# GpSimd adds slabs and squares ahead of the matmuls with ones in a hybrid decoder layer

### Which function is being tuned?

```python
def layer(x, hist_a, hist_b, ...):
    h = rmsnorm(x, g_mix)                                  # "n1"
    z = jnp.einsum('btd,dc->btc', h, w_in)
    b_gate, c_gate, v, glu_val, glu_gate = jnp.split(z, 5, axis=-1)
    conv_a, new_a = causal_dwconv(c_gate * v, hist_a, conv_a_w)         # width 3
    y_a = b_gate * conv_a
    u_b = glu_val * jax.nn.sigmoid(glu_gate)
    conv_b, new_b = causal_dwconv(u_b, hist_b, conv_b_w)                # width 31
    y_b = jax.nn.silu(layernorm(conv_b + conv_b_bias, ln_b_g, ln_b_b))
    x = x + jnp.einsum('btc,cd->btd', jnp.concatenate([y_a, y_b], axis=-1), w_out)
    h2 = rmsnorm(x, g_ffn)                                 # "n2"
    f = jax.nn.silu(jnp.einsum('btd,df->btf', h2, w_gate)) * jnp.einsum('btd,df->btf', h2, w_up)
    x = x + jnp.einsum('btf,fd->btd', f, w_down)
    return x, new_a, new_b                                 # and a final rmsnorm, "fin"
# layernorm: (x - mean) * rsqrt(mean((x - mean)^2) + eps) * g + b, over 512 channels
```

### What does the change do?

For each layer-norm block GpSimd adds the four slabs into `lnm` (which lies where `bcm` lies) and the four squares into the last one's tile, and TensorE does one matmul with ones on each. ScalarE makes the squares among its copies of the last two C/V slabs, two after each copy. TensorE takes each block's statistics after the first B unit of a slab instead of ahead of it, and VectorE's order follows. In the first norm of the second group GpSimd adds squares in pairs, and TensorE does one matmul for each pair.

```diff
@@ TensorE
-                begin = 6 if summed else 0
+                paired = which == "n1" and g > 0
+                begin = 6 if summed else (1 if paired else 0)
                 for dc in range(max(first, begin), last + 1):
-                    if summed and dc == 6:
+                    if paired and dc % 2 == 0:
+                        continue
+                    if paired:
+                        w.wait_ge(*after("pair", g, dc, bi))
+                    elif summed and dc == 6:
                         w.wait_ge(*after("sum", g, which, 6, bi))
...
-                for j in range(4):
-                    w.wait_ge(*after("cb_in", g, j))
-                    mm = e.matmul(ps[:, p1, 0:n1 - n0], ones[:, :], cbT[:, j, n0:n1], start=(j == 0), stop=(j == 3))
-                mm.then_inc(sem["mm_ln"], hit("mm_ln", ("ln1", g, bi)))
-                for j in range(4):
-                    w.wait_ge(*after("lnsq", g, bi, j))
-                    e.matmul(ps[:, p2, 0:n1 - n0], ones[:, :], sq[:, sq_of.get((g, "ln", j, bi), 0), 0:n1 - n0], start=(j == 0), stop=(j == 3)).then_inc(
-                        sem["mm_ln"], hit("mm_ln", ("ln2", g, bi, j)))
+                w.wait_ge(*after("lnmsum", g, bi, 3))
+                e.matmul(ps[:, p1, 0:n1 - n0], ones[:, :], lnm[:, n0:n1], start=True, stop=True).then_inc(
+                    sem["mm_ln"], hit("mm_ln", ("ln1", g, bi)))
+                w.wait_ge(*after("lnsum", g, bi, 3))
+                e.matmul(ps[:, p2, 0:n1 - n0], ones[:, :], sq[:, sq_of.get((g, "ln", 3, bi), 0), 0:n1 - n0], start=True, stop=True).then_inc(
+                    sem["mm_ln"], hit("mm_ln", ("ln2", g, bi)))
...
                 for j in range(4):
-                    if j < NB:
-                        ln_stats(g, j)
                     for bi in range(NB):
                         unit(slab_b(g, j // 2), j % 2, 8, hs, g, "b", (g, j), bi, "ya", h1, free=(j % 2 == 1 and bi == NB - 1))
+                        if bi == 0 and j < NB:
+                            ln_stats(g, j)
@@ ScalarE
                         e.activation(tmp[:, t, 0:n1 - n0], ps[:, bank_of["c", g, j, bi], 0:n1 - n0], AF.Copy).then_inc(
                             sem["c_copied"], hit("c_copied", ("ccopy", g, j, bi)))
+                        if j >= 2:
+                            for n in range(2 * (NB * (j - 2) + bi), 2 * (NB * (j - 2) + bi) + 2):
+                                ln_square(g, n % NB, n // NB)
...
                 for bi in range(NB):
-                    for j in range(4):
-                        ln_square(g, bi, j)
                     ln_mean(g, bi)
@@ VectorE
-                ln_var(g, 0)
-                for bi in range(NB):
-                    gate_a(g, 0, bi)
...
+                for j in range(3):
+                    gate_a(g, j, 0)
+                    ln_var(g, j)
+                    if j == 2:
+                        for k in range(1, 4):
+                            ln_apply(g, 0, k)
+                    for bi in range(1, NB):
+                        gate_a(g, j, bi)
+                    if j == 1:
+                        ln_apply(g, 0, 0)
@@ GpSimd
+            def add_pair(g, dc, bi):
+                n0, n1 = GROUPS[g][3][bi]
+                mine = sq[:, sq_of[g, "n1", dc, bi], 0:n1 - n0]
+                w.wait_ge(*after("sq", g, "n1", dc, bi))
+                e.tensor_tensor(mine, sq[:, sq_of[g, "n1", dc - 1, bi], 0:n1 - n0], mine, ALU.add).then_inc(
+                    sem["pair_done"], hit("pair_done", ("pair", g, dc, bi)))
+
+            def add_ln(g, j):
+                for bi, (n0, n1) in enumerate(GROUPS[g][3]):
+                    total = lnacc[:, 0, n0:n1]
+                    w.wait_ge(*after("cb_in", g, j - 1))
+                    w.wait_ge(*after("cb_in", g, j))
+                    if j > 1:
+                        w.wait_ge(*after("lnmsum", g, bi, j - 1))
+                    if g and j == 3:
+                        w.wait_ge(*after("o", g - 1, bi, 7))
+                    e.tensor_tensor(lnm[:, n0:n1] if j == 3 else total, cbT[:, 0, n0:n1] if j == 1 else total, cbT[:, j, n0:n1], ALU.add).then_inc(
+                        sem["lnmadd_done"], hit("lnmadd_done", ("lnmsum", g, bi, j)))
+                    mine, total = sq[:, sq_of[g, "ln", j, bi], 0:n1 - n0], lnacc[:, 1, n0:n1]
+                    w.wait_ge(*after("lnsq", g, bi, j - 1))
+                    w.wait_ge(*after("lnsq", g, bi, j))
+                    if j > 1:
+                        w.wait_ge(*after("lnsum", g, bi, j - 1))
+                    e.tensor_tensor(mine if j == 3 else total, sq[:, sq_of[g, "ln", 0, bi], 0:n1 - n0] if j == 1 else total, mine, ALU.add).then_inc(
+                        sem["lnadd_done"], hit("lnadd_done", ("lnsum", g, bi, j)))
...
                         load_history(g, 3)
+                    if j in (1, 2):
+                        add_ln(g, j)
                 for q in range(2):
                     w.wait_ge(*after("conv", g, 3, q))
                 e.dma_start(out=head, in_=w8_d[14]).then_inc(sem["head_in%d" % g], hit("head_in%d" % g, ("head_in", g), by=16))
+                add_ln(g, 3)
                 for jj in range(2):
                     ahead(slab_b(g, jj))
...
                     for dc in range(8):
+                        if hf == 1 and dc >= 2:
+                            for k in (4 * (dc % 2) + 1, 4 * (dc % 2) + 3):
+                                add_pair(g + 1, k, (dc - 2) // 2)
                         ahead(slab_down(g, hf, dc))
                         if hf == 1 and 1 <= dc <= 6:
                             for bi in range(NB):
```

More of the change, by code:

```diff
@@ L163 @@
        "cvsave_done", "cvn_done", "lnv_done", "lnx_done", "ya_done", "x_done", "f_done", "o_done"]
-    + ["sum_done"]
+    + ["sum_done", "pair_done", "lnadd_done", "lnmadd_done"]
     + ["par_in", "wc_in", "mask_in", "hist_a_in", "hist_b_out", "nap_out", "nas_out"]
@@ L235, in build_nc @@
         bcr = sb("bcr", [128, TGMAX])
+        with nc.sbuf_tensor("lnm", [128, TGMAX], F32R) as lnm:
+            pass
         bcm = bcf = sb("bcm", [128, TGMAX])
+        lnacc = sb("lnacc", [128, 2, TGMAX])
         par = sb("par", [128, NPARAM])
@@ L475, in square @@
                     w.wait_ge(*after("x_dn", g, 1, dc, bi))
-                summed = dc < 6 and which != "n1"
-                s = square_slot((g, which, dc, bi), ("sum", g, which, max(dc, 1), bi) if summed else ("stat", g, which, dc, bi))
+                freed_by = ("stat", g, which, dc, bi)
+                if which != "n1" and dc < 6:
+                    freed_by = ("sum", g, which, max(dc, 1), bi)
+                elif which == "n1" and g and dc % 2 == 0:
+                    freed_by = ("pair", g, dc + 1, bi)
+                s = square_slot((g, which, dc, bi), freed_by)
                 src = row(xin, g, bi, dc) if which == "n1" else row(X, g, bi, dc)
@@ L536, in ln_square @@
                 w.wait_ge(*after("cb_in", g, j))
-                s = square_slot((g, "ln", j, bi), ("ln2", g, bi, j))
+                s = square_slot((g, "ln", j, bi), ("lnsum", g, bi, max(j, 1)) if j < 3 else ("ln2", g, bi))
                 e.activation(sq[:, s, 0:n1 - n0], cbT[:, j, n0:n1], AF.Square).then_inc(
@@ L543, in ln_mean @@
                 w.wait_ge(*after("ln1", g, bi))
-                if g:
-                    w.wait_ge(*after("o", g - 1, bi, 7))
                 e.activation(bcm[:, n0:n1], ps[:, bank_of["ln1", g, bi], 0:n1 - n0], AF.Copy, scale=D / GW).then_inc(
@@ L761, in ln_var @@
                     sem["lnv_done"], hit("lnv_done", ("lnm2", g, bi)))
-                w.wait_ge(*after("ln2", g, bi, 3))
+                w.wait_ge(*after("ln2", g, bi))
                 w.wait_ge(*after("lnm2", g, bi))
```

### Where does the old version spend its time?

One profiled execution on the slowest core, in us unless ns is written; L12 is line 12 of the kernel. 1 busy time (PEld: TensorE's weight loads), 2 busy tenths in 40 slices (PEclk: granted clock), 3 DMA queues, 4 the chain that ended last, 5 costly groups with the idle time before them and its releaser, 6 DMA issues.

```text
span 867.3 us, 14155 instructions; the slowest of 8 cores (857.3 to 867.3 us)
## 1 busy us (share of the span) xinstructions
PE 825.9 (95%) x4920; PEld 816.8 (94%) x4920; DVE 375.4 (43%) x689; ACT 242.7 (28%) x491; POOL 135.5 (16%) x191
## 2 busy tenths in 40 slices
PE   3899998999999999999999979999999999999995
PEld 1699998999999999999999968999999999999995
DVE  1346879572222222122266838587621232212237
ACT  2432346441111001112456212355311100111232
POOL 1000002430000000000351120106200000000142
PEclk9899999899999999999999999999999999999998
DMA  8518769053432353344742994660544345443515
GB/s 231 201 49 290 173 202 293 1 194 100 144 114 80 123 194 118 127 131 130 264 131 98 298 344 119 220 239 7 189 154 139 102 147 184 136 138 129 185 49 195
DMA packets 34229, 138.03 MB, mean 159 GB/s; under 512 B 3936, under 2 KB 14624, under 8 KB 25056
## 3 DMA queue, kind: packets, MB, share of 16 engines
q0 software_dynamic: 17712, 100.21, 35.4%
q1 hardware_dynamic: 16160, 36.38, 13.9%
q10 hardware_dynamic: 288, 0.52, 0.2%
HBM read 118.88 MB, written 10.03 MB: 149 GB/s over the span
## 4 chain that ended last, share of the span: by engine, by line
PE 87%; DMA 8%; DVE 2%; SPq 1%; issue 1%; ACT 1%; DVEq 0%; ACTq 0%; POOLq 0%
PE ps L335 75%; PE ps L354 5%; PE ps L370 5%; DMA xin<-xT 3%; DMA cbuf<-yfT 2%; DMA yT<-X 2%; DMA wsl<-w 1%; DVE X L658 1%; PE ps L320 1%; SPq L1103 1%; PE ps L383 1%; PE ps L379 0%; ACT L457 0%; ACT bcm L499 0%; SPq L1069 0%
## 5 line engine op out<-in xcount | busy, mean ns | idle before, releaser
L335 PE MATMUL ps<-hT,wsl 128*128 128x384 f32 (+1 forms) x2976 | 497.9, 327 | 2.5 <-DVE hT L651 2.3
L335 PEld LDWEIGHTS ps<-hT,wsl 128*128 128x128 f32 x2976 | 492.4, 189 | 5.1 <-issue 4.8
L335 PE MATMUL ps<-yfT,wsl 128*128 128x384 f32 (+1 forms) x1176 | 201.1, 330 | 4.2 <-DMA wsl<-w 4.1
L335 PEld LDWEIGHTS ps<-yfT,wsl 128*128 128x128 f32 x1176 | 198.6, 190 | 4.8 <-issue 4.8
L798 DVE TENSOR_TENSOR yfT<-ps,tmp 128x384 fp32r<-128x384 f32 (+1 forms) x132 | 70.5, 536 | 259.8 <-PE ps L335 256.6
L616 ACT ACTIVATE tmp<-ps 128x384 f32<-128x384 f32 (+1 forms) x132 | 62.2, 474 | 357.3 <-PE ps L335 357.3
L956 POOL DMA_DIRECT2D wsl<-w x69 | 37.9, 549 | 476.6 <-PE ps L335 465.1
L804 DVE TENSOR_TENSOR X<-X,ps 128x384 f32<-128x384 f32 (+1 forms) x96 | 50.5, 531 | 107.1 <-PE ps L335 82.7
L479 ACT ACTIVATE sq<-X 128x384 fp32r<-128x384 f32 (+1 forms) x96 | 47.0, 505 | 75.2 <-DVE X L804 51.7
L991 POOL TENSOR_TENSOR cvp<-cvp,sq 128x384 f32<-128x384 f32 (+1 forms) x48 | 47.6, 999 | 28.8 <-ACT sq L479 27.6
L354 PE MATMUL ps<-cbuf,yfT 128*128 128x288 f32 (+1 forms) x216 | 39.3, 341 | 7.8 <-DVE cbuf L704 4.2
(11 more groups left out here) (58 smaller groups left out, 428.0 us busy)
## 6 DMA issues: line engine op xcount, KB each, us to landing
wsl<-w POOLq DMA_DIRECT2D x69, 1024.0 KB, 6.3
wsl<-wd POOLq DMA_DIRECT2D x28, 704.0 KB, 4.7
X<-xT SPq DMA_DIRECT2D x10, 768.0 KB, 13.2
xin<-xT SPq DMA_DIRECT2D x8, 768.0 KB, 9.3
yT<-X SPq DMA_DIRECT2D x6, 768.0 KB, 14.8
yT<-X SPq DMA_DIRECT2D x8, 384.0 KB, 2.5
hT<-wd POOLq DMA_DIRECT2D x4, 704.0 KB, 7.9
cbuf<-yfT SPq DMA_DIRECT2D x16, 144.0 KB, 11.4
```

Of the source, the lines that this page charges most:

```text
L335: mm = e.matmul(ps[:, k, 0:n1 - n0], weights[:, (kc * mw + m) * 128:(kc * mw + m + 1) * 128], src(bi, kc), start=(kc == 0), stop=(kc == kc ...
```

### How fast was the old version?

| | |
|---|---|
| time, median of 3 runs | 869.47 us (867.88 to 871.91) |
| span of the profiled execution | 867.3 us, the slowest of 8 cores (857.3 to 867.3) |
| that core's mean granted TensorE clock | 0.985 |
| TensorE busy | 825.9 us, 95%, 4920 matmuls |
| VectorE, ScalarE, GpSimd busy | 375.4, 242.7 and 135.5 us |
| TensorE in the chain that ended last | 87% |

### What happened to the run time?

The edit cost 2.0% of the run time.

The kernel with the change takes 887.37 us (median of 4 runs, 885.18 to 888.21) against 870.04 us before (867.88 to 871.91, 4 runs): the ratio is 1.0203, 95% interval 1.0185 to 1.0222. It is slower by about 17 us.

A forecast was written before the change was run, and what follows sets the result against it. TensorE was taken to bound the kernel where the change acts: 7.9 us of matmuls saved, less 5.9 us of stalls, leaves 2.0 us, so 867.5 us, range 862.5 to 871.5.

The forecast's parts named there:

- What the change removes: Matmuls with ones in both layer norms (3.2 and 2.8 us) and second group's first norm (1.9 us): 7.9 us saved.
- GpSimd's order: First group: GpSimd issues two slabs before adding the fourth; sums at about 122.7 us, TensorE standing about 2.4 us.
- The second group's stall: Second group: shorter C/V, and twelve earlier additions (about 11 us) queued behind late squares; TensorE stalls 3.3 us.
- The down stage: Issue, three sums and two pairs on GpSimd take 0.57 + 2.95 + 1.96 us against 5.72 us of matmuls; 0.2 us lost.
- The way to the other side: Both groups: additions take 1.2 us while VectorE works beside them, both stalls grow by 2.8 us, giving 873 us.

### Why was the prediction wrong?

The prediction was 867.5 us (862.5 to 871.5), with 0.11 for slower by over 0.5%; 887.4 us was measured, against 870.0 us before. Where a group's stretch is named below, it runs from the first C/V matmul behind the long convolution to the first of the output projection, on core 5.

**The main cause.** GpSimd's additions in SBUF held VectorE's instructions on data in SBUF, and VectorE's products, which free TensorE's PSUM banks, came late. In the second group a one-column scalar_tensor_tensor of the short convolution, 0.22 us before, took 6.40 us beside six additions without a gap, the next, 0.23 us before, took 4.34 us, and TensorE stood for 10.2 us. VectorE's busy time rose by 25.5 us for the same 689 instructions. With as many additions put into the kernel before, read by nobody, the time rose by 1.4% (881.82 against 869.45 us, interval 0.9 to 1.9%), TensorE standing 8.9 us for the same products; with the whole change but additions of 16 columns, the median over cores at a high clock was 864.0 us against 862.3 before. The rest of the loss is the sums coming late by themselves and the down stage, and TensorE's lower clock behind the waits adds to each; all three are below.

The Trainium skill has the rule, on the page "SBUF — State Buffer", section "Who interferes with whom": "A DVE instruction with two SBUF inputs contends with a GpSimd instruction that reads SBUF, not with one that only writes it". The same section of the Trainium skill has copies and tensor_scalar among those that can contend with GpSimd, by their two-port modes. The runs agree: in the kernel before with GpSimd fills that nobody reads, which only write, one-column scalar_tensor_tensors kept their 0.21 us, while a copy of two columns took 11.18 us; which mode the copy ran in, no trace shows. The Trainium skill also says there, of the two-port modes, that whoever issues first has the shared ports for the whole instruction. Here a hold lasted over many GpSimd instructions without a gap (six additions, and ten fills with two DMA issues between them), and the measurement decides.

Point by point:

- *What the change removes, 7.9 us of matmuls with ones.* Right. One matmul of 0.18 us stands where four took 0.71, and 48 matmuls are gone. The additions that come in their place were counted as 42; they are 48, 36 for the layer norms and 12 pairs, as GpSimd's 239 instructions against 191 show. The forecast time did not use that count.
- *GpSimd's order: two DMA issues until 120.7 us, the first block's sums at 122.7, TensorE standing 2.4 us in the first group.* The mechanism was right and the size too small. TensorE came to B at 117.4 us on the profiled core and stood 3.7 + 0.8 us for sums that were there at 122.3 and 123.8 us. Two terms were mis-sized: the earlier additions, counted in the second group only, kept GpSimd until 120.2 us in the first too, and an addition took 1.01 to 1.81 us beside VectorE's short convolution, not 0.98. With most of that convolution left out in this slab, the same earlier additions took 1.00 to 1.03 us and ended at 118.4 us: VectorE holds GpSimd as well.
- *The second group's stall, put at 3.3 us, as lateness of the sums.* This is the step that failed, a wait that was given to the wrong engine. The sums' lateness was near that: the first block's came at 573.0 us to a TensorE that had been ready since 569.2. But the wait was 10.2 us, and for VectorE's product of the fourth C/V slab, which came last because the short convolution ahead of it was held. The prediction looked at GpSimd's queue and at TensorE, and never asked what VectorE does between 560 and 565 us.
- *The down stage, 0.2 us lost.* Too small for the same reason. By the prediction's own terms, 5.48 us of GpSimd's work against 5.72 us of matmuls, it should have lost nothing there. Beside sums and pairs, four of VectorE's scalings of the first norm took 5.44 us where they had taken 3.50, and the next four 4.98; the adds to x, the squares and the pairs behind them came late, and TensorE waited 2.5 us. With the pairs alone in the kernel before, the time from the first sums of that norm to those of the final norm was 37.0 us against 35.2 us: 1.9 us of matmuls saved, 3.7 us lost.
- *The clock.* Not in the sum. After both long waits TensorE's granted clock was down. On core 5 of the kernel after, whose wait of the first group ended at 123.2 us, one window (length, busy time and count, granted clock, DMA share, GB/s):

```profile
124.00:131.00 7.00, 6.95 (x26) 0.64 1.06 329
```

  At 0.64 of 2.4 GHz, a mix of its two levels (1.2 and 2.4 GHz), 24 matmuls of B took 6.79 us on that core against 4.40 us before, and in the second group, at 0.63 between 568.0 and 574.5 us, 5.59 against 3.97 us: 4.0 us more. With additions of 16 columns the waits ahead of the same matmuls were 1.4 us each, and they took 4.42 and 3.97 us.
- *The way to the other side, additions of 1.2 us beside a busy VectorE, 873 us.* It named the neighbour and looked at the wrong one of the two: it priced what VectorE does to GpSimd, not what GpSimd does to VectorE. It gave 873 us where 887 us came.

On core 5 the waits of the two groups (4.7 and 10.1 us), the down stage (3.7), the slower matmuls (4.0) and the gates in the output projection (1.2) come to 23.7 us, where the prediction had 5.9. Less the 7.9 us of matmuls that is 15.8 of the 17.8 us by which this core's span grew; 2.0 us were not traced.

The trace of the kernel before had shown the hold. VectorE's timeline there, in the down stage, the same four instructions of 384 columns each time:

```profile
442.67 3.50 DVE L651 SCALAR_TENSOR_TENSOR hT<-xin,par,bcr 128x384 fp32r<-128x384 f32 x4 [1.94 <-ACT bcr L502]
...
447.48 5.11 DVE L651 SCALAR_TENSOR_TENSOR hT<-xin,par,bcr 128x384 fp32r<-128x384 f32 x4
...
455.92 3.12 DVE L651 SCALAR_TENSOR_TENSOR hT<-xin,par,bcr 128x384 fp32r<-128x384 f32 x4 [1.93 <-ACT bcr L502]
...
460.35 2.20 DVE L651 SCALAR_TENSOR_TENSOR hT<-xin,par,bcr 128x384 fp32r<-128x384 f32 x4
```

Beside GpSimd's three sums four of them took 3.50, 5.11 and 3.12 us; with GpSimd silent, 2.20 us. Two inputs from SBUF on both engines, and up to 2.9 us lost in one place: 18 more additions a group beside a short convolution of the same kind could not be free. A run of the changed kernel in which VectorE makes only the first product of the third slab's short convolution, and none of its additions, adds the last part: the 10.2 us wait went away, the second group's stretch fell from 43.8 to 38.3 us, and the hold moved to the fourth slab's convolution, where two instructions took 6.76 us.

What is not settled: why additions held VectorE for the length of one in some places (one- and two-column instructions of 0.95 to 0.97 us in the first group) and of six in others (6.40 us in the second group, and with the unread additions a tensor_scalar of 4.75 us in the first). An order that puts GpSimd's additions where VectorE only reads PSUM was not tried.

### What carries over to other kernels?

Before work goes from TensorE to a GpSimd that looks idle, list what VectorE does in the same microseconds: every VectorE instruction with two SBUF inputs, and every copy, cast or tensor_scalar in SBUF, can stand for as long as GpSimd works without a gap, however small it is. Compare the mean time of one form with and without GpSimd beside it in the trace at hand; when it differs, price the move in VectorE's delay and follow that delay to the buffer or PSUM bank that TensorE needs. Here 7.9 us of matmuls went, and the kernel became 17 us slower.

### What did the runs show of the hardware?

- A VectorE copy of two columns, 0.17 us alone, took 11.18 us beside ten GpSimd fills of 1.1 us each, with two DMA issues among them and no gap: the hold can be as long as the run of GpSimd instructions, not as one of them.
- The VectorE products of an input in PSUM and one in SBUF did not change: one of 384 columns took 0.56 us beside additions and without them.
- GpSimd is held too: its additions of 384 columns took 0.98 us alone and up to 1.81 us beside VectorE's short convolution.
- An addition of 384 columns with both inputs the same tile took 0.82 us on GpSimd, and 0.98 us with two tiles.
